# An early one-element tanh and a second gate buffer in a recurrent block on eight cores

## What was changed

ACT computes a tanh of one element into a spare column (121) of the small tile behind the square root and the pieces of each of units 0 to 22; nothing reads that column. The Gelu result of the gate branch has two buffers, by the parity of the channel block, in place of one, and the Gelu of block `c` waits for the product of block `c-2` in place of that of block `c-1`.

```diff
-        gg = at("gg", [128, W], F32, R_D + O_XT)
+        gg = [at("gg%d" % i, [128, W], F32, R_D + O_XT + 4128 * i) for i in range(2)]
...
                     act.wait_ge(result, RESULT_NO[p])
-                    if p[1] >= 1:
-                        act.wait_ge(ylg_done, p[1])
-                    act.activation(out=gg[:, GW * p[2]:GW * (p[2] + 1)], in_=ps[:, bk, 0:GW],
+                    if p[1] >= 2:
+                        act.wait_ge(ylg_done, p[1] - 1)
+                    act.activation(out=gg[p[1] % 2][:, GW * p[2]:GW * (p[2] + 1)], in_=ps[:, bk, 0:GW],
                                    func=AF.Gelu_apprx_tanh).then_inc(gg_out, 1)
...
                 for p in PLAN[i][1]:
                     read_piece(p)
+                if i + 1 < NPRE:
+
+                    act.activation(out=sm[:, 121:122], in_=sm[:, 72:73], func=AF.Tanh)
                 if i < 14:
                     tile_squares(10 + i)
...
-                    dve.tensor_tensor(out=ylgT[:, c, :], in0=gg[:, :], in1=hs[q][:, :], op=ALU.mult).then_inc(ylg_done, 1)
+                    dve.tensor_tensor(out=ylgT[:, c, :], in0=gg[c % 2][:, :], in1=hs[q][:, :], op=ALU.mult).then_inc(ylg_done, 1)
```

## The program it belongs to

```python
h = rmsnorm(x, g_mix)
p = h @ w_in
xc = causal_dwconv(lru_x, lru_conv_w) + lru_conv_b
r = sigmoid(einsum(xc, w_a) + b_a); i = sigmoid(einsum(xc, w_x) + b_x)
log_a = -LRU_C * softplus(-lam) * r
a = exp(log_a); u = sqrt(-expm1(2.0 * log_a)) * (i * xc)
h_t = a_t * h_(t-1) + u_t                      # recurrence along the sequence
y_lru = (gelu(lru_gate) * h) @ lru_w_out
...                                            # short conv, merge, w_o, ConvFFN, final norm
```

## The kernel as it stood

| what | before |
|---|---|
| time, median of 3 (lowest to highest) | 2108.17 us (2105.93 to 2111.11) |
| the profiled execution's own time; its span | 2108.9 us; 2107.3 us (slowest core, 6) |
| busy PE / DVE / ACT, whole span | 90% / 51% / 36% |
| 400 to 450 us: busy PE, DVE, ACT | 43.93, 40.13, 31.16 us of 50 |
| 535 to 663 us (last eight units): busy PE, DVE, ACT | 111.72, 81.48, 102.30 us of 128 |
| PE clock granted in these two stretches | 1.00, 0.98 of full |
| gate tanh's table loads (L727) on the chain of waits from 140 us on | at 156.08, 190.73, 205.40, 258.67, 292.31, 404.17, 419.51, 508.22 us |

### One profiled run, no edit

One profiled execution on the slowest core, in us unless ns is written; L12 is line 12 of the kernel. 1 busy time (PEld: TensorE's weight loads), 2 busy tenths in 40 slices (PEclk: granted clock), 3 DMA queues, 4 the chain that ended last, 5 costly groups with the idle time before them and its releaser, 6 DMA issues.

```text
span 2107.3 us, 30435 instructions; the slowest of 8 cores (2094.2 to 2107.3 us)
## 1 busy us (share of the span) xinstructions
PE 1901.6 (90%) x11660; PEld 1153.0 (55%) x11732; DVE 1064.5 (51%) x1206; ACT 749.1 (36%) x843; POOL 114.1 (5%) x196
## 2 busy tenths in 40 slices
PE   0768889897997999999996999999999999999987
PEld 0434444443554666666664665565565655655566
DVE  3537778788663111111363455535545456455447
ACT  3349678576774000000221332131221312313233
POOL 0000000000000000000000000000000000000025
PEclk9988999998999999999997999999999999999998
DMA  9975853324544345434654344254343533534404
GB/s 241 239 196 146 160 133 100 61 40 69 82 70 87 61 70 91 79 63 67 142 110 86 73 80 80 41 100 80 61 81 67 92 64 59 101 65 76 80 1 161
DMA packets 41709, 197.83 MB, mean 94 GB/s; under 512 B 3936, under 2 KB 18528, under 8 KB 20832
## 3 DMA queue, kind: packets, MB, share of 16 engines
q0 software_dynamic: 19008, 136.85, 37.8%
q1 hardware_dynamic: 22560, 59.05, 8.9%
HBM read 324.33 MB, written 8.39 MB: 158 GB/s over the span
## 4 chain that ended last, share of the span: by engine, by line
PE 70%; DVE 12%; ACT 7%; issue 5%; DMA 4%; SPq 1%; DVEq 0%; ACTq 0%; POOLq 0%
PE ps L582 28%; PE ps L361 16%; PE ps L602 12%; PE ps L535 4%; PE ps L399 3%; DVE xc L969 3%; PE ps L431 3%; PE ps L633 2%; DMA xs<-xmT 2%; DVE rr L1040 2%; DMA xm<-xmT 1%; DMA xt<-xw 1%; ACT xc L715 1%; SPq L1252 1%; DVE ii L1033 1%
## 5 line engine op out<-in xcount | busy, mean ns | idle before, releaser
L582 PE MATMUL ps<-h2T,slab 128*128 128x342 bf16 x4128 | 600.6, 307 | 0.0
L582 PEld LDWEIGHTS ps<-h2T,slab 128*128 128x128 bf16 x4128 | 399.9, 97 | 200.5 <-issue 2.9
L399 PE MATMUL ps<-hT,slab 128*128 128x342 bf16 (+1 forms) x1456 | 238.7, 321 | 32.4 <-DVE zT L934 19.9
L602 PE MATMUL ps<-gated,slab 128*128 128x512 bf16 x1125 | 250.3, 381 | 17.9 <-DVE xr L1150 16.5
L1130 DVE SCALAR_TENSOR_TENSOR acv<-upv,par_s,acv 128x1024 f32<-128x1024 f32 x88 | 112.8, 1282 | 247.9 <-ACT acv L854 247.9
L361 PE MATMUL ps<-hT,slab 128*128 128x342 bf16 x1536 | 230.5, 308 | 0.0
L399 PEld LDWEIGHTS ps<-hT,slab 128*128 128x128 bf16 x1456 | 145.9, 101 | 127.5 <-issue 45.7
L602 PEld LDWEIGHTS ps<-gated,slab 128*128 128x128 bf16 x1152 | 112.5, 98 | 154.5 <-issue 22.9
L1150 DVE TENSOR_TENSOR xr<-ps,xr 128x1024 f32<-128x1024 f32 x144 | 172.1, 1220 | 42.3 <-PE ps L602 42.1
L361 PEld LDWEIGHTS ps<-hT,slab 128*128 128x128 bf16 x1536 | 149.5, 97 | 75.8
L1130 DVE SCALAR_TENSOR_TENSOR acg<-upg,par_s,acg 128x1024 f32<-128x1024 f32 x88 | 112.8, 1282 | 133.2 <-ACT acg L854 133.2
(11 more groups left out here) (130 smaller groups left out, 1829.7 us busy)
## 6 DMA issues: line engine op xcount, KB each, us to landing
slab<-w_up POOLq DMA_DIRECT2D x44, 1024.0 KB, 8.0
slab<-w_inp POOLq DMA_DIRECT2D x36, 1024.0 KB, 11.6
xt<-xw SPq DMA_DIRECT2D x24, 1024.0 KB, 11.6
slab<-w_dn POOLq DMA_DIRECT2D x22, 1024.0 KB, 9.3
xT<-xpT POOLq DMA_DIRECT2D x12, 1024.0 KB, 20.7
xm<-xmT SPq DMA_DIRECT2D x16, 514.0 KB, 21.4
xs<-xmT SPq DMA_DIRECT2D x48, 171.0 KB, 3.5
wst<-w_lx SPq DMA_DIRECT2D x8, 1024.0 KB, 17.2
```

Source lines behind the costliest of these rows:

```text
L399: last = pe.matmul(ps[:, bk, 0:c1 - c0], lhsT=wv[:, k, w0:w0 + 128], rhs=hT[:, k, c0:c1], start=(k == 0), stop=(k == KC - 1))
L582: last = pe.matmul(ps[:, 3 * wi + g, 0:GW], lhsT=wv[:, k, wi * 128:wi * 128 + 128], rhs=h2T[:, g, k, :], start=(k == 0), stop=(k == KC - 1))
L602: last = pe.matmul(ps[:, d0 + nb, :], lhsT=wd[cl // 2][:, cl % 2, m * 128:(m + 1) * 128], rhs=gated[H % 2][:, cl, nb * 512:(nb + 1) * 512] ...
```

## On the chip

Change in run time: -0.41%.

The kernel with both parts takes 2098.89 us (median of 7 runs, lowest 2097.41), the kernel before 2111.11 us (median of 7, the three of the table above among them; lowest 2105.93). The ratio is 0.9959 with a 95% interval of 0.9948 to 0.997, so about 8.6 us of 2108 (2108.17 x 0.0041).

What follows compares the result with a forecast made beforehand. The prediction took the recurrent units, before 663 us, as bound by TensorE, VectorE and ScalarE handing work on in turn, none full. Sum: 2108 - 7 (buffers) - 7 (early tanh) = 2094 us, range 2083 to 2103 us.

Steps and rivals of the forecast that it cites:

- Buffers: 0.86 us a unit, about 7 us: Last eight units: a second gate buffer removes TensorE's 0.86 us idle time per unit, about 7 us in eight.
- Early tanh: moves loads, removes none, two more of them: Units 0 to 22: gate tanh loads, 1.28 us each, move into earlier waits; two more where a window's square root follows.
- Early tanh: about 7 us from eight loads on the chain of waits: Units 0 to 22: eight gate tanh loads on the chain of waits, moved earlier, bring 7 us.
- The three before 210 us: Three chain loads before 210 us move ahead of a DMA wait, gaining up to 1.28 us each.
- five later ones: Five chain loads after the three before 210 us, counted at 0.6 to 1.28 us each.
- the prediction's working for the unit at 404 us: Unit at 404 us: tanh 1.28 us earlier, conv start from 406.47 to about 405.9 behind VectorE's scaling, 0.6 us gained.
- The reading that most units gain nothing: Units where the conv start already waited for VectorE's scaling, 31.1 us in total, gain nothing from the early tanh.
- The other side (2106 us, no gain): Recurrent units: TensorE and tile loads set the pace, additions cost 2 to 3 us; chances: within 0.3% 0.12, slower 0.02.

Runs made afterwards that it cites:

- after: The kernel before with both parts, the early tanh in units 0 to 22 and the second gate buffer: 2098.89 us against 2111.11, ratio 0.9959.

## Afterwards

### Why the prediction was right, and where its sum was off

**Main cause.** The gain of 8.6 us is mostly that of the second gate buffer. With it alone the kernel took 2102.15 us (ratio 0.9968, 0.9953 to 0.9983, or 6.7 us), and the last eight units, from scan 23 to scan 31 (VectorE makes one scan in each unit), fell from 124.5 to 117.9 us by the mean of the cores. With the early tanh alone the units in the middle of the last eight kept their 15.76 us. It took 1.8 us off the units before the last eight, and nothing that can be told from noise off the whole: 2107.6 us against 2108.0 at equal clock. The prediction had the first part right in cause and size. It put the second at 7 us, and this term is the main reason why it named 2094 us where 2098.9 was measured.

**Buffers: 0.86 us a unit, about 7 us.** Right, with some luck in the number. The prediction took not ScalarE's wait of 1.52 us but TensorE's of 0.86 us, since TensorE's own work would be the next limit. Measured: 15.75 to 14.75 us a unit in the middle, so 1.0 us and not 0.86, because TensorE's idle time is counted from the modelled end of its matmuls; from start to start the two groups around the wait moved from 1.44 to 0.44 us apart. And the gain came in six units, not eight: these six took 94.5 us before and 87.8 with both parts, while the first of the eight gained 0.6 us and the last lost 0.5. Eight times 0.86 is near six times 1.1 by chance. That TensorE is the limit then was shown by taking away one more table load per unit (a Tanh for the Gelu, with two buffers): the middle units stayed at 14.75 us, and ScalarE's wait for TensorE grew from 1.70 to 3.13 us. That the buffer was one link of a loop and not a toll by itself was shown by the same exchange with one buffer: 14.55 to 14.74 us.

**Early tanh: moves loads, removes none, two more of them.** Right in kind, too few in number: 25 loads became 29 in this part (23 at the tiny tanh, 4 left at the gate tanh, 2 at the windows' square roots). A window's square root behind the tiny tanh costs two loads, its own and one at the next gate tanh, and there are two such windows.

**Early tanh: about 7 us from eight loads on the chain of waits.** This term was too large; it measured 2.8 us from scan 0 to 23 with both parts, 1.8 with the tanh alone, where executions in which these units are unchanged differ by up to 1.3 us (366.2 to 367.5). Of its eight loads:

- The three before 210 us were taken to move ahead of a DMA wait, at up to 1.28 us each. They gave nothing; from scan 0 to scan 4 the kernel with both parts took 0.5 us more. One of them, that of unit 0, has no early tanh in front of it and stayed where it was. The other two did move ahead of the squares that wait for a tile. But ScalarE is busy from the root to these squares, so the squares come later (1.52 us on the core that was read), the buffer comes free later, and the next tile with it: those of the next unit waited for their tile on six cores of eight in place of one. From scan 1 to scan 2 it took 17.7 us in place of 16.7 with the tanh alone. With the tanh left out of the first three units (and three others) this was 16.9 us again.
- One of the five later ones (258.67 us) stands behind a window's square root, which undoes the early load; it is on the chain of after too, at 259.41 us.
- Three gave what the prediction's working for the unit at 404 us said, part of a load each. There the conv start moved by 0.60 us, as predicted. By the mean of the cores the units of the loads at 292.31 and 419.51 us became 0.86 and 0.65 us shorter (16.14 to 15.28, 18.58 to 17.93), and that of the load at 404.17 us 0.4 us, because the conv start then waits for VectorE's scaling. Those waits grew from 31.1 to 39.2 us.
- The last (508.22 us) gave its own unit nothing, 13.63 us before and after: the conv start there already waited for the scaling. The unit behind it became 0.4 us shorter.

The reading that most units gain nothing was right and could be pushed further: with 42 table loads taken out, nearly both of each of units 0 to 22, by an Exp in place of the root, eleven units did not change by more than 0.02 us and the stretch gained 9.0 us. Beside that, 7 us from merely moving one load a unit was too much.

**The other side (2106 us, no gain).** It named the right ingredients, tile loads in the first units and added work, but they only ate the tanh's part.

The Trainium skill, on the page "ScalarE: Activation LUTs", section "Table sets: the hidden batching unit", puts exp and tanh in one set and sqrt in another, and advises grouping calls by set. The trace agrees on the sets: Exp follows the gate tanh without a load, the root has one of 1.28 us. What the grouping is worth was not in the number of loads here but in where they stood: 42 loads less, 54 us of ScalarE's time, brought 9.0 us.

Left open: how much of the early tanh reaches the slowest core. Alone, at equal clock, it took 1.6 us off the mean core (2100.4 to 2098.8) and 0.4 off the slowest, where single executions of one kernel differ by 4 to 5 us; with both parts the ratio is 0.9959 against 0.9968 with the buffers alone, and the two intervals overlap.

### What to carry to other kernels

Price an operation moved into a wait by the next wait behind it: where the successor also needs another engine, only the difference is gained. A wait for a single buffer is one link of a loop; what its removal brings is set by the next engine's own work. Read it as the idle time of that engine in each turn (0.86 us in the bracket here, 1.0 from start to start and measured), not as the wait that goes (1.52 us). Moving a table load early only helped where the engine stood idle later (up to 0.9 us of 1.28 in a unit); where it was busy throughout, it delayed the squares behind it by 1.52 us, and through them the transfers that wait for them. Look also for an operation between the early load and its use that needs another table: each of the two here made two loads more.

### What the runs showed of the hardware

A change of function table cost its load, 1.28 us, and hardly more: in after the last piece's Gelu started at 570.03, the load at 570.49 and the first Exp at 571.79 us.

```profile
570.03 0.44 ACT L697 ACTIVATE gg<-ps 128x342 f32<-128x342 f32 x1
570.49 1.28 ACT L783 ACT_TABLE_LOAD   x1
...
571.79 1.25 ACT L783 ACTIVATE ab<-rr,small 128x1024 f32<-128x1024 f32 x1
```

The Trainium skill ("ScalarE: Activation LUTs", section "What ACT_TABLE_LOAD costs") gives about 1283 ns for the load, with which the trace agrees, and about 1380 ns more for a drain, 2.66 us a switch. Here the three starts leave no room for it: 0.02 us from the Gelu's end to the load, and 0.02 us from the load's end to the Exp. The measurement decides.

In the last eight units the gate tanh followed the Gelu without a load, so `Gelu_apprx_tanh` and `Tanh` were served by one loaded set.
